# The gate blocks of chunks 0 and 1 ahead of their pointwise and attention products

**Trace summary.** How to read it: one execution, slowest core, us unless ns; L and a number is a source line. 1 busy time by engine, 2 the same in 40 slices (tenths; PEclk the granted TensorE clock), 3 DMA queues, 4 the chain that set the end, 5 groups by cost and what they waited for, 6 DMA issues and landing times.

```text
span 1867.4 us, 23593 instructions
## 1 busy us (share of the span) xinstructions
PE 1838.4 (98%) x8424; PEld 1499.9 (80%) x8424; DVE 833.7 (45%) x1481; ACT 728.6 (39%) x1147; POOL 787.1 (42%) x376
## 2 busy tenths in 40 slices
PE   8999999999999999999999999997999899999998
PEld 6887777888888777788888888886888678888887
DVE  5024334343110454443249989956333464455202
ACT  5333333333333454443342233247233374444313
POOL 3443344444444333344444543443444454444442
PEclk9999999999999999999999999999999999999999
DMA  5333332333333323232333444331333323333332
GB/s 169 109 85 86 90 90 79 92 95 90 91 99 104 101 74 96 79 99 83 100 90 101 106 88 91 80 77 47 92 101 101 90 75 92 93 101 91 112 96 96
DMA packets 293549, 174.20 MB, mean 93 GB/s; under 512 B 16368, under 2 KB 280072, under 8 KB 293472
## 3 DMA queue, kind: packets, MB, share of 16 engines
q1 hardware_dynamic: 280528, 165.17, 30.9%
q0 software_dynamic: 2448, 7.93, 1.6%
q10 hardware_dynamic: 10496, 0.07, 0.3%
HBM read 170.95 MB, written 2.20 MB: 93 GB/s over the span
## 4 chain that ended last, share of the span: by engine, by line
PE 94%; ACT 2%; DVE 2%; DMA 1%; issue 0%; POOL 0%; SPq 0%; DVEq 0%; ACTq 0%; POOLq 0%
PE proj L1832 23%; PE proj L1834 23%; PE proj L1833 22%; PE A L1919 1%; PE PV L1952 1%; PE A L2076 1%; PE A L2078 1%; PE A L2077 1%; PE A L2358 1%; PE A L2356 1%; PE A L2357 1%; PE PV L1956 1%; PE A L1925 1%; PE A L1935 1%; DMA wraw<-w_in 1%; PE A L2015 1%
## 5 line engine op out<-in xcount | busy, mean ns | idle before, releaser
L525 POOL TENSOR_TENSOR wlo<-wraw,whi 128x1024 fp32r<-128x1024 f32 (+1 forms) x305 | 724.0, 2377 | 1007.5 <-ACT whi L659 1007.3
L659 ACT ACTIVATE whi<-wraw 128x1024 fp32r<-128x1024 f32 (+1 forms) x304 | 318.8, 1049 | 759.6 <-DMA wraw<-w_in 169.5
L1832 PE MATMUL proj<-Hh,whi 128*128 128x512 f32 x1448 | 584.8, 404 | 0.2 <-POOL wlo L525 0.2
L1834 PE MATMUL proj<-Hh,wlo 128*128 128x512 f32 x1448 | 566.4, 391 | 0.0
L1833 PE MATMUL proj<-Hl,whi 128*128 128x512 f32 x1448 | 565.9, 391 | 0.0
L1832 PEld LDWEIGHTS proj<-Hh,whi 128*128 128x128 f32 x1448 | 273.1, 189 | 62.4 <-issue 5.2
L1833 PEld LDWEIGHTS proj<-Hl,whi 128*128 128x128 f32 x1448 | 273.2, 189 | 60.9 <-issue 6.5
L1834 PEld LDWEIGHTS proj<-Hh,wlo 128*128 128x128 f32 x1448 | 272.8, 188 | 58.2
L1515 DVE SCALAR_TENSOR_TENSOR A<-cin,dwT,A 128x512 f32<-128x512 f32 x232 | 175.1, 755 | 6.8
L1832 PE MATMUL proj<-Oh,whi 128*128 128x512 f32 x256 | 101.0, 394 | 0.0
L1834 PE MATMUL proj<-Oh,wlo 128*128 128x512 f32 x256 | 99.7, 389 | 0.0
(11 more groups left out here) (437 smaller groups left out, 2747.2 us busy)
## 6 DMA issues: line engine op xcount, KB each, us to landing
wraw<-w_in SPq DMA_DIRECT2D x68, 512.0 KB, 3.8
wraw<-fox_w_in SPq DMA_DIRECT2D x57, 512.0 KB, 3.6
wraw<-ret_w_in SPq DMA_DIRECT2D x44, 512.0 KB, 3.7
wraw<-w_up SPq DMA_DIRECT2D x44, 512.0 KB, 3.7
wraw<-w_out SPq DMA_DIRECT2D x40, 512.0 KB, 4.0
wraw<-w_down SPq DMA_DIRECT2D x22, 512.0 KB, 3.5
wraw<-w_mem_kv SPq DMA_DIRECT2D x16, 512.0 KB, 4.0
wraw<-conv_pw_w SPq DMA_DIRECT2D x8, 512.0 KB, 3.9
```

The source lines that it names most:

```text
L525: pool.tensor_tensor(wlo[s][:, 0:r, :], wraw[s][:, 0:r, :], whi[s][:, 0:r, :].bitcast(F32), ALU.subtract).then_inc(w_lo, 1)
L659: f(whi[s][:, 0:r, :], wraw[s][:, 0:r, :], ACT.Copy).then_inc(w_hi, 1)
L1832: mm(dst, whi[s][:, c, :], xh, start=(first and c == 0), stop=False)
L1834: ins = mm(dst, wlo[s][:, c, :], xh, start=False, stop=(last and c == chunks - 1))
```

**Old kernel.**

| what | value |
|---|---|
| median of three executions | 1871.74 us (1870.78 to 1872.85) |
| the profiled execution, its time | 1870.47 us |
| the profiled execution, its span | 1867.4 us |
| TensorE busy | 1838.4 us, 98% of the span |
| VectorE busy | 833.7 us, 45% |
| ScalarE busy | 728.6 us, 39% |
| GpSimd busy | 787.1 us, 42% |
| share of TensorE in the chain that ended last | 94% |
| granted TensorE clock, mean | 0.995 |

**Task.**

```
a = dilated_attention(q, k, v, rel_bias).reshape(B, S, ATTN_OUT)     # 4 joined heads of 128
y_a = a @ w_attn_out                                                # 512 -> 1024
c = causal_depthwise_conv(c_val * sigmoid(c_gate), conv_dw_w, conv_dw_b)
c = silu(layer_norm(c, conv_ln_g, conv_ln_b))
y_c = c @ conv_pw_w                                                 # 1024 -> 1024
g_a, g_c = split(sigmoid(gates + b_gate))      # gates: two blocks of 1024 columns of h @ w_in
mixed = g_a * y_a + g_c * y_c
out = mixed @ w_out
```

**Modification.** In the phase "mix" the first eight blocks come in another order: gate a and gate c of chunk 0, gate a and gate c of chunk 1, then pointwise and attention output of chunk 0, then those of chunk 1. Loads and splits of the weights follow the same order, turns 0 and 1 are written out, and the loop begins with turn 2. Two more buffers hold the gates of chunk 1. VectorE's low part of the last head (`d_result(last)`) stands behind the third gate block, ahead of the scaling of X (`mix_norm`); the rounding of chunk 0's mix to its high part (`mix_hi(0)`) stands behind the third weight split of the second turn.

```diff
+MIX_FIRST = ((0, 0), (0, 1), (1, 0), (1, 1), (0, 2), (0, 3), (1, 2), (1, 3))
...
+                ta1 = sb("ta1", [P, S], F32, dil)
+                tc1 = sb("tc1", [P, S], F32, dil)
...
             if name == "mix":
+                if isinstance(i, int) and i < 2:
+                    i, b = MIX_FIRST[4 * i + b]
                 return ((w_win, i * P + GATES0, 0, 8), (w_win, i * P + (GATES0 + D), 0, 8), (w_pw, i * P, 0, 8),
                         (w_ao, i * P, 0, 4))[b]
...
+            def first_tanh(k):
+
+                act.wait_ge(evac, PH["mix"].g(0, k) + 1)
+                at = V_HALFGATE + 8 * (k % 2) + k // 2
+                f((ta, tc, ta1, tc1)[k][:], mg[:], ACT.Tanh, scale=0.5, bias=vec[:, at:at + 1]).then_inc(m_tanh, 1)
...
-            for b in range(3):
+            for b in range(4):
                 split("mix", 0, b)
                 if b == 0:
                     layer_norm(9)
                     d_vtok(last, 2)
                     for x in range(4):
                         d_copy(last, x, x)
-                if b < 2:
-                    mix_tanh(0, b)
-            d_result(last)
-            split("mix", 0, 3)
-            with act.Fori(1, KC) as i:
+                if b == 2:
+                    d_result(last)
+                first_tanh(b)
+            for b in range(4):
+                split("mix", 1, b)
+                if b == 2:
+                    mix_hi(0)
+            with act.Fori(2, KC) as i:
...
-            for b in range(2):
+            for b in range(4):
                 if b:
-
                     dve.wait_ge(m_tanh, b)
                 mix_gate(0, b)
-                layer_norm(9 + b)
+                if b < 2:
+                    layer_norm(9 + b)
+                if b == 2:
+                    d_result(last)
             mix_norm(0)
-            mix_conv(0)
-            d_result(last)
-            mix_sum(0)
-            with dve.Fori(1, KC) as i:
-                own.turns(1, KC, 1, i)
+            mix_norm(1)
+            mix_conv(0, 1, 0)
+            mix_sum(0, 1, 1)
+            mix_lo(0)
+            mix_conv(1, 1, 2, tc1)
+            mix_sum(1, 1, 3, ta1)
+            with dve.Fori(2, KC) as i:
+                own.turns(2, KC, 1, i)
...
-            for b in range(3):
-                if b == 2:
-
-                    pe.wait_ge(l_lo, KC)
-                products("mix", 0, b, b, (Ch, Cl, 0) if b == 2 else H)
+            for b in range(4):
+                products("mix", 0, b, b, H)
                 if b == 0:
                     d_values(h, 2)
                     pe.wait_ge(l_normed, KC)
...
+            pe.wait_ge(l_lo, KC)
+            products("mix", 1, 0, 0, (Ch, Cl, 0))
             pe.wait_ge(d_lo, JOINED)
-            products("mix", 0, 3, 3, (Ah, Al, 0), chunks=JOINED)
-            with pe.Fori(1, KC) as i:
+            products("mix", 1, 1, 1, (Ah, Al, 0), chunks=JOINED)
+            products("mix", 1, 2, 2, (Ch, Cl, 0))
+            products("mix", 1, 3, 3, (Ah, Al, 0), chunks=JOINED)
+            with pe.Fori(2, KC) as i:
```

More of the change, by code:

```diff
@@ L500, in _ @@
                     continue
-                pars = pairs(name)
-                with sp.Fori(0, TURNS[name] // pars) as h:
+                pars, first = pairs(name), 0
+                if name == "mix":
+                    first = 2
+                    for i in range(2):
+                        for b in range(4):
+                            load(name, i, b)
+                with sp.Fori(first, TURNS[name] // pars) as h:
                     for par in range(pars):
@@ L574, in turns @@
             def turns(name):
-                pars = pairs(name)
-                with pool.Fori(0, TURNS[name] // pars) as h:
+                pars, first = pairs(name), 0
+                if name == "mix":
+                    first = 2
+                    for i in range(2):
+                        for b in range(4):
+                            split(name, i, b)
+                with pool.Fori(first, TURNS[name] // pars) as h:
                     for par in range(pars):
@@ L1656, in mix_norm, with mix_conv, mix_sum @@
                 own.mark(stt(ch(X, i), ch(X, i), col, rms1[:], ALU.mult, ALU.mult))
-            def mix_conv(i):
-                arrived("mix", i, 2)
+            def mix_conv(i, turn=None, b=2, of=tc):
+                turn = i if turn is None else turn
+                arrived("mix", turn, b)
                 dve.wait_ge(m_tanh, i * 2 + 2)
[L1662 to L1668, removed]
+                stt(yc[:], of[:], 1.0, proj[PH["mix"].bank(b)][:], ALU.add, ALU.mult).then_inc(evac, 1)
+            def mix_sum(i, turn=None, b=3, of=ta):
+                turn = i if turn is None else turn
+                arrived("mix", turn, b)
+                stt(ya[:], of[:], 1.0, proj[PH["mix"].bank(b)][:], ALU.add, ALU.mult).then_inc(evac, 1)
+                dve.wait_ge(evac, PH["mix"].g(turn, b) + 1)
                 tt(mixed[:], ya[:], yc[:], ALU.add).then_inc(m_mixed, 1)
```

**Estimate beforehand.** The prediction took TensorE to bound the kernel, busy all of 92 us from 1308 us on. Savings of 3.8 us less 0.4 us on ScalarE gave a net gain of 3.4 us: 1868.3 us, range 1867.0 to 1870.2.

**Outcome.** Run time stayed within half a per cent, down by 0.18%.

| | median | lowest to highest | executions |
|---|---|---|---|
| kernel before | 1870.94 us | 1867.15 to 1874.83 us | 20 |
| changed kernel | 1867.53 us | 1865.24 to 1870.12 us | 20 |

The ratio is 0.9982, with a 95% interval from 0.9976 to 0.9988. Of 1870.94 us that is 3.4 us less, with an interval of 2.2 to 4.5 us. The change made the kernel faster, by a little less than 0.2%. The profiled execution of the changed kernel has a span of 1865.7 us (1867.4 us before).

A forecast was written before the change was run, and what follows sets the result against it.

The forecast's parts named there:

- Both waits of TensorE, for Cl and for Al, vanish whole.: TensorE before the products on Ch/Cl and Ah: idle of 2.05 and 1.38 us vanishes, saving 3.8 us in all by starts.
- The last head's low part follows the gate of chunk 1, in time for the block that needs it.: VectorE's low part Al, placed behind the gate of chunk 1, is ready well before the fifth block needs it; 1.5 us saved.
- A larger fourth weight block gives back 0.4 us on ScalarE.: ScalarE's high part of a 1,024-column gate block takes 1.04 instead of 0.62 us, ahead of the turned scores' copies; 0.4 us lost.
- Over a microsecond of slack for VectorE's emptying of the banks, behind ScalarE's rounding of chunk 0's mix.: Chunk 0's half rounding stands behind a late-loaded weight's high part; the queue leaves over a microsecond, so little chance of a stall.
- the prediction's way to a slower kernel: VectorE's emptying of the banks slips behind the half rounding block after block, TensorE stalls, some 1876 us; chance of slower 0.03.

**Why the prediction was right in its total and wrong in one step.**

The main cause of the gain is that two waits of TensorE vanished: 2.05 us for Cl, the last low part of the convolution branch, which the gate blocks of chunk 1 now fill, and 1.38 us for Al, the last head's low part, which VectorE now makes ahead of a read-out that waits for TensorE. The measured time fell from 1870.94 to 1867.53 us. In the traces the stretch around the waits, from ScalarE's scaling of the last head's scores to TensorE's first matmul of turn 2, fell from 44.64 us to 42.15 us. The 42.15 us are from a second trace of the changed kernel; its first shows 42.85 us at a lower granted clock, 0.96 instead of 1.00.

Step by step:

- *Both waits of TensorE, for Cl and for Al, vanish whole.* So it was. The matmuls on Ch and Ah start 0.23 us after the ones ahead of them. With only the low part of the last head moved in the old order of blocks, the 1.38 us wait went and the 2.0 us wait stayed; with that low part put back behind the read-out in the changed kernel, 1.38 us of wait came back, the Cl wait stayed away and the stretch grew by 1.57 us. The prediction gave 1.5 us to the Al wait, 2.1 us to the Cl wait and 0.1 us more to each.
- *The last head's low part follows the gate of chunk 1, in time for the block that needs it.* Right: it starts at 1304.45 us, and the product that needs it at 1314.46 us (that is the sixth block; the prediction said the fifth). But the prediction did not tell apart which part of the change hides which wait. The 11 us of new blocks do nothing for the Al wait. Its cure is the order on VectorE, and it works without them.
- *A larger fourth weight block gives back 0.4 us on ScalarE.* Right, and nearly exact. From ScalarE's scaling of the scores to TensorE's first matmul of the weighting the kernel before took 9.96 us (1283.73 to 1293.69), and the old order with only the low part moved 9.95 us. The changed kernel in its second trace took 10.37 us (1286.28 to 1296.65), and its two variants 10.37 and 10.38 us.
- *Over a microsecond of slack for VectorE's emptying of the banks, behind ScalarE's rounding of chunk 0's mix.* This step failed. The wait that the prediction held unlikely exists, once in the kernel: 0.89 us and 0.94 us in two traces, 1.05 to 1.2 us by starts. How the slack was reckoned the prediction does not say. In the trace two things used it up. The rounding waited for the weight's high part until 1322.54 us, and VectorE's low part of the mix behind it took 2.47 us, beside GpSimd's low part of a weight from 1322.71 to 1325.11 us, where it had taken 0.68 us at 1315.58 us in the kernel before. With 0.68 us the read-out behind it would have ended at 1324.46 us, 0.9 us before TensorE wanted the bank (an estimate from these rows; no run had the late rounding without the slow low part). With the rounding one place earlier the low part still took 2.48 us, but the wait was gone, and the stretch took 1.08 us less, 41.07 us. The wait did not spread from block to block, as the prediction's way to a slower kernel supposed: behind the first matmul of turn 2 the six traces show 538.3 to 539.3 us, with no order by kernel.

So the right sum by the traces is 3.9 us for the two waits by starts, less 0.4 us on ScalarE, less 1.1 us for the new wait: 2.4 us, and the second trace shows 2.49 us. The 3.9 us are 2.3 us for Cl (from the start of the last attention products to the next block the kernel before took 3.99 us, 1295.36 to 1299.35, and the changed one 1.70 us, 1296.30 to 1298.00) and 1.6 us for Al (1.76 us between starts instead of 0.23, and 0.1 us for a slower first matmul). The forecast of 3.4 us lacked that last term. The measured median difference is 3.4 us with an interval of 2.2 to 4.5 us, which holds both. The agreement of 3.4 with 3.4 is therefore in part luck, and no proof of the sum.

One thing more stands behind the Cl wait, and the prediction took it as given. Rows of the kernel before, VectorE, GpSimd and TensorE's last attention products:

```profile
1290.33 1.29 DVE L1605 SCALAR_TENSOR_TENSOR Cl<-C,Ch 128x512 fp32r<-128x512 f32 x2
...
1295.36 1.95 PE L2208 MATMUL PV<-dST,dv 128*128 128x128 f32 x16
...
1296.25 2.51 POOL L525 TENSOR_TENSOR wlo<-wraw,whi 128x1024 fp32r<-128x1024 f32 x1 [3.47 <-ACT whi L659]
...
1296.46 2.84 DVE L1605 SCALAR_TENSOR_TENSOR Cl<-C,Ch 128x512 fp32r<-128x512 f32 x1
```

The last low part of Cl took 2.84 us, where the others took 0.68 us, and it too ran beside GpSimd's subtraction. At 0.68 us it would have ended at 1297.14 us, before TensorE was through with the attention products at 1297.31 us. By this estimate the 2.05 us wait was made almost whole by VectorE's slow instruction. The new blocks cover it and do not cure it: in the changed kernel the same instruction took 2.86 us. Keeping GpSimd's subtraction away from it might remove the wait in the old order too; no run tried that.

What stays open is whether the 0.9 us between the trace's 2.5 and the median's 3.4 us is real. The other three kernels, too, came out 0.7 to 1.2 us better by their ratios than by their stretches: 2.6 against 1.7 us with only the low part moved (after the correction for its clock), 2.1 against 0.9 with the low part put back, 4.3 against 3.6 with the rounding earlier. But these are not independent signs, as all of them are taken against the same single trace and the same 31 executions of the kernel before. One way in which the difference could be real: after a wait TensorE's granted clock fell in some executions. After the 2.05 us wait for Cl the kernel with only the low part moved had a granted clock of 0.76 over the next 24 matmuls, at a cost of 1.59 us, and the kernel before in its own trace had 1.00 there. Without the wait there may be no such fall. But the first trace of the changed kernel shows a fall too, a few microseconds earlier, and six traces do not give a frequency. This is argued and not shown.

**What to carry to other kernels.**

Where an engine waits for two operands one behind the other, look at each wait by itself: one can be filled with other work, and the other may need only a line moved ahead of something that waits for the engine you want to feed. The second is the cheaper, and here it was worth 1.6 of the 3.9 us. Before you fill a wait, compare the instruction that ends it with its own usual time; here it took 2.84 us instead of 0.68.

When written-out turns replace turns of a loop, follow every instruction that releases a bank through its queue: what stands ahead of it, when that can start (a load just landed is the usual culprit), and which other engine is at work meanwhile. Take its duration from a row where that neighbour is busy, not from its usual one.

For a change of a few tenths of a per cent, measure in the traces a stretch with fixed ends around it, and take a second trace of the same kernel before a line is put down to the change.

**What the runs showed of the hardware.**

VectorE's `scalar_tensor_tensor` on two operands in SBUF, 128x512, took 0.68 us when GpSimd was idle and 2.46 to 2.48 us in four traces where GpSimd's subtraction (2.4 us) had begun about 0.5 us ahead of it. The last low part of Cl, begun 0.2 us behind such a subtraction, took 2.84 to 2.89 us in all six traces. In the trace of the changed kernel GpSimd ended at 1325.11 and VectorE at 1325.65 us, 0.54 us later: as if nearly all of its work had waited until GpSimd was done. The Trainium skill, "SBUF — State Buffer", section "SBUF: two separate sides", says that the two engines share a pair of ports, and that when VectorE's instruction has two inputs in SBUF and GpSimd's reads SBUF, whichever starts first holds the pair for its whole instruction and the other is blocked. The trace agrees with it, by those 0.54 us.

A read-out with one operand in PSUM was not slowed. In the kernel before, GpSimd's subtraction ran from 1325.50 to 1327.90 us, and `yc`, begun meanwhile, took its usual time:

```profile
1325.50 2.40 POOL L525 TENSOR_TENSOR wlo<-wraw,whi 128x1024 fp32r<-128x1024 f32 x1 [2.94 <-ACT whi L659]
...
1325.93 0.69 DVE L1662 SCALAR_TENSOR_TENSOR yc<-acc,proj 128x512 f32<-128x512 f32 x1 [2.83 <-PE proj L1834]
```

TensorE's clock was at its lower level, 1.2 GHz, after the 5.6 us wait in all six traces (granted clock 0.50, 0.43 us from matmul to matmul instead of 0.23), and came back after 8 to 12 slow matmuls of 512 columns, for the same kernel after 9 in one execution and 8 in another. It also fell after shorter pauses, but not always: from the sixth matmul on after the 2.05 us wait for Cl in the trace of the low part moved alone (granted clock 0.76 over the 24 matmuls), not after the same wait in the trace of the kernel before. In the first trace of the changed kernel it fell over the turning of the scores, after waits of 1.33 and 0.55 us, and not after waits of 0.93 and 0.55 us at the same places in its second trace; the two windows of the first (busy times of PE, PEld, DVE, ACT, POOL; then the granted clock, DMA share, GB/s):

```profile
1284.00:1286.80 2.80, 0.96 (x8) 0.76 (x8) 2.80 (x6) 2.80 (x8) 0.00 (x0) 0.98 0.61 177
1286.80:1290.20 3.40, 3.40 (x12) 3.08 (x13) 2.30 (x5) 3.34 (x6) 0.00 (x0) 0.51 0.03 9
```

The Trainium skill, "TensorE: Matmul & The Clock Gate", section "What's actually happening", says that the chip's look at TensorE's activity is not tied to the program's start. That fits with equal waits that were followed by a fall in one execution and not in another; it isn't shown here that nothing else differed.
